# A decoder block on one core: who requests w_ada in the FFN, where b_ada is added, and the order of the first loads

**Profiler page.** How to read it: one execution, slowest core, us unless ns; L and a number is a source line. 1 busy time by engine, 2 the same in 40 slices (tenths; PEclk the granted TensorE clock), 3 DMA queues, 4 the chain that set the end, 5 groups by cost and what they waited for, 6 DMA issues and landing times.

```text
span 1715.1 us, 29228 instructions
## 1 busy us (share of the span) xinstructions
PE 1613.0 (94%) x11650; PEld 1503.3 (88%) x11650; DVE 1127.8 (66%) x1283; ACT 814.8 (48%) x1052; POOL 5.5 (0%) x10
## 2 busy tenths in 40 slices
PE   1999999998999999999996999999999999999997
PEld 1899998877999979999885999999999998788886
DVE  5677766886676778777545676677666666444444
ACT  4456775656244624434444445444444544344332
POOL 0000000000000000000000000000000000000000
PEclk9899999998899989999998999999999999999999
DMA  8899987874248968886654576666666666455553
GB/s 303 284 334 326 320 267 234 288 247 139 79 153 289 324 223 291 296 288 239 217 191 146 173 240 224 219 221 212 217 229 223 196 194 200 152 190 196 195 187 132
DMA packets 196858, 389.32 MB, mean 227 GB/s; under 512 B 18445, under 2 KB 31503, under 8 KB 196007
## 3 DMA queue, kind: packets, MB, share of 16 engines
q1 hardware_dynamic: 196775, 388.17, 67.7%
HBM read 386.02 MB, written 2.10 MB: 226 GB/s over the span
## 4 chain that ended last, share of the span: by engine, by line
PE 70%; DVE 12%; DMA 7%; issue 5%; ACT 4%; DVEq 1%; SPq 1%; ACTq 0%; POOL 0%
PE ps L550 13%; PE ps L554 13%; PE ps L552 13%; PE ps L579 8%; PE ps L577 8%; PE ps L578 8%; DMA ada<-in_w_ada 7%; DVE w_lo L1238 3%; ACT w_hi L897 2%; DVE acc L1272 2%; PE ps L736 2%; DVE conv_a L1633 1%; DVE acc L1261 1%; PE ps L633 1%; DVE conv_v L1633 1%
## 5 line engine op out<-in xcount | busy, mean ns | idle before, releaser
L1238 DVE TENSOR_TENSOR w_lo<-raw,w_hi 128x1024 fp32r<-128x1024 f32 x530 | 624.8, 1221 | 466.7 <-ACT w_hi L897 465.4
L897 ACT ACTIVATE w_hi<-raw 128x1024 fp32r<-128x1024 f32 x530 | 531.9, 1051 | 707.0 <-PE ps L554 479.5
L550 PE MATMUL ps<-h2t,w_hi 128*128 128x256 f32 x1408 | 393.0, 279 | 17.8 <-DVE w_lo L1238 17.8
L554 PE MATMUL ps<-h2t,w_lo 128*128 128x256 f32 x1408 | 389.9, 277 | 0.0
L552 PE MATMUL ps<-h2t,w_hi 128*128 128x256 f32 x1408 | 389.9, 277 | 0.0
L550 PE MATMUL ps<-ht,w_hi 128*128 128x256 f32 x1152 | 326.3, 283 | 4.5 <-DVE ht L1324 4.0
L552 PE MATMUL ps<-ht,w_hi 128*128 128x256 f32 x1152 | 322.5, 280 | 0.0
L554 PE MATMUL ps<-ht,w_lo 128*128 128x256 f32 x1152 | 322.4, 280 | 0.0
L550 PEld LDWEIGHTS ps<-h2t,w_hi 128*128 128x128 f32 x1408 | 264.4, 188 | 20.8 <-DVE w_lo L1238 20.8
L552 PEld LDWEIGHTS ps<-h2t,w_hi 128*128 128x128 f32 x1408 | 265.1, 188 | 0.0
L554 PEld LDWEIGHTS ps<-h2t,w_lo 128*128 128x128 f32 x1408 | 264.3, 188 | 0.0
(11 more groups left out here) (259 smaller groups left out, 1978.2 us busy)
## 6 DMA issues: line engine op xcount, KB each, us to landing
ada<-in_w_ada SPq DMA_DIRECT2D x192, 512.0 KB, 6.4
raw<-in_w_ffn_up SPq DMA_DIRECT2D x176, 512.0 KB, 4.6
raw<-in_w_in SPq DMA_DIRECT2D x168, 512.0 KB, 5.1
raw<-in_w_ffn_down SPq DMA_DIRECT2D x88, 512.0 KB, 4.0
raw<-in_w_branch_b SPq DMA_DIRECT2D x32, 512.0 KB, 5.0
raw<-in_w_mix_out SPq DMA_DIRECT2D x32, 512.0 KB, 4.3
raw<-in_w_branch_a SPq DMA_DIRECT2D x16, 512.0 KB, 5.6
raw<-in_w_q_up SPq DMA_DIRECT2D x12, 256.0 KB, 3.9
```

What stands on the lines that cost most here:

```text
L550: mm(o, w_hi[:, s, k, cols], moving[:, kt, 0], start=opens, stop=False, skip_group_check=True)
L554: ins = mm(o, w_lo[:, s, k, cols], moving[:, kt, 0], start=False, stop=stop, skip_group_check=True)
L897: A(w_hi[:, slot], raw[:, slot], ACT.Copy).then_inc(hi_done, 1)
L1238: V.tensor_tensor(w_lo[:, slot], raw[:, slot], w_hi[:, slot].bitcast(F32), ALU.subtract)\
```

**Old kernel.**

| what | value |
|---|---|
| time, median of 3 runs | 1722.73 us (1721.78 to 1725.47) |
| profiled execution: its own time, and its span | 1716.92 us, 1715.1 us |
| busy: TensorE, VectorE, ScalarE | 94%, 66%, 48% of the span |
| DMA | 389.32 MB, mean 227 GB/s |
| granted clock of TensorE, mean | 0.977 |
| chain that ended last, by engine | PE 70%, DVE 12%, DMA 7% (all of `w_ada`), issue 5%, ACT 4% |

**Computes.**

```python
mod = (silu(c) @ w_ada + b_ada)            # six parts of 2048
shift_m, scale_m, gate_m, shift_f, scale_f, gate_f = split(mod, 6)
h = rmsnorm(x, g_pre_mix) * (1 + scale_m) + shift_m
z = h @ w_in                               # 2048 x 11088; then the MLA and GLA branches
y = merged @ w_mix_out
x = x + gate_m * rmsnorm(y, g_post_mix)
h = rmsnorm(x, g_pre_ffn) * (1 + scale_f) + shift_f
u = h @ w_ffn_up                           # 2048 x 11264; then a causal depthwise conv of width 3
a, val = split(conv(u), 2)
f = (gelu(a) * val) @ w_ffn_down           # 5632 x 2048
x = x + gate_f * rmsnorm(f, g_post_ffn)
```

**Patch.**

- FFN: ScalarE, on its own DMA queue, requests the units of `w_ada`, behind the splits j = 4 and j = 8 of each half of a group; VectorE uses the four units at four spread places of the group (three units stood between the splits of the first half before, the fourth behind two more splits).
- `b_ada` for `gate_m` and `gate_f`: one row is put by DMA into row 0 of the `acc` that GpSimd cleared, and the four matmuls of one row in `gate_rows` are gone.
- Start: positions and `x` (in two halves) are requested ahead of all of `w_ada`, and the first weights behind all 16 units.
- Start: the first chunk of `h` is made in two halves of two k-tiles (the sums over `acc`, `mod`, high part, low part), and the first pair of the first product has an order of its own, all that needs the first half ahead of the rest. The later chunks are made in halves as well.

```diff
                 small(rows[dst0:dst0 + n, 0, :], as_rows(v), first_rows_loaded)
             sp.dma_start(fixed[:], const_f).then_inc(const_loaded, 16)
-            for a in range(3):
-                load_ada(a)
             sp.dma_start(pos_i[:], positions[0:1, :].to_broadcast([P, S])).then_inc(pos_loaded, 16)
-            sp.dma_start(x_tok[:], x[0].rearrange("(t p) d -> p t d", p=P)).then_inc(x_loaded, 16)
-            for a in range(3, 14):
+            for t in range(NT):
+                sp.dma_start(x_tok[:, t], x[0, t * P:(t + 1) * P, :]).then_inc(x_loaded[t], 16)
+            for a in range(16):
                 load_ada(a)
             load_pair(0)
-            for a in range(14, 16):
-                load_ada(a)
             load_pair(1)
...
+                if k == MOD_3 + 4:
+                    sp.wait_ge(acc_zero, 1)
+                    sp.dma_start(acc[0:1, :], b_ada[0:1, 2 * D:3 * D]).then_inc(bias_loaded, 16)
...
-                    for b in range(4):
-                        c0 = 2 * D + b * UC
-                        sp.dma_start(brow_m[32 * b:32 * b + 1, :], b_ada[0:1, c0:c0 + UC]).then_inc(post_loaded, 16)
+                if k == MOD_4 + 6:
+                    sp.wait_ge(acc_zero, 2)
+                    sp.dma_start(acc[0:1, :], b_ada[0:1, 5 * D:6 * D]).then_inc(bias_loaded, 16)
...
-            u0, a0 = 2 * FFN, 5 * ADA_BLOCK
-
-            def ffn_loads(g, with_ada):
-
+            u0 = 2 * FFN
+            with sp.Fori(0, FF // UC) as g:
                 for part in range(2):
                     for j in range(8):
                         load_unit(u0 + 16 * g + 8 * part + j, (u0 + j) % RING,
                                   two_kt(w_ffn_up, 256 * j, part * FF + UC * g))
-                        if with_ada and 8 * part + j in (9, 11, 13, 15):
-                            n = (j - 1) // 2
-                            sp.wait_ge(ada_used, a0 + 4 * g + n)
-                            sp.dma_start(ada[:, 3], w_ada[bass.ds((2 * g + n // 2) * P, P), bass.ds(5 * D + n % 2 * AC, AC)])\
-                                .then_inc(ada_loaded[3], 16)
-
-            with sp.Fori(0, 8) as g:
-                ffn_loads(g, True)
-            with sp.Fori(8, 11) as g:
-                ffn_loads(g, False)
-            for b in range(4):
-                c0 = 5 * D + b * UC
-                sp.dma_start(brow_f[32 * b:32 * b + 1, :], b_ada[0:1, c0:c0 + UC]).then_inc(bias_f_loaded, 16)
...
+            def first_pair(moving):
+
+                for j in range(2):
+                    pe.wait_ge(lo_done, j + 1)
+                    pe.wait_ge(h_lo, j + 1)
+                    for b in range(2):
+                        for f in range(2):
+                            o = ps[:, b, f * S:(f + 1) * S]
+                            cols = slice((2 * b + f) * P, (2 * b + f + 1) * P)
+                            for k in range(2):
+                                kt = 2 * j + k
+                                mm(o, w_hi[:, j, k, cols], moving[:, kt, 0], start=f == 0 and kt == 0, stop=False,
+                                   skip_group_check=True)
+                                mm(o, w_hi[:, j, k, cols], moving[:, kt, 1], start=False, stop=False,
+                                   skip_group_check=True)
+                                ins = mm(o, w_lo[:, j, k, cols], moving[:, kt, 0], start=False, stop=kt == 3,
+                                         skip_group_check=True)
+                        if j == 1:
+                            ins.then_inc(tile_ready, 1)
...
                 pe.wait_ge(ada_used, KT * (q + 1))
                 if q:
-                    pe.wait_ge(mod_ready, q)
-                for i in range(8):
-                    c0 = (q % 2) * AC + i * P
-                    ins = mm(ps[:, 4, i:i + 1], acc[:, c0:c0 + P], ones[:, 0:1], start=True, stop=True)
-                ins.then_inc(mod_psum, 1)
+                    pe.wait_ge(mod_ready, 2 * q)
+                for half in range(2):
+                    for i in (2 * half, 2 * half + 1, 4 + 2 * half, 5 + 2 * half):
+                        c0 = (q % 2) * AC + i * P
+                        ins = mm(ps[:, 4 + 3 * half, i:i + 1], acc[:, c0:c0 + P], ones[:, 0:1], start=True, stop=True)
...
-            def gate_rows(used, brow):
+            def gate_rows(used):
 
                 pe.wait_ge(ada_used, used)
                 for b in range(4):
                     cols = slice(b * UC, (b + 1) * UC)
-                    mm(ps[:, 4 + b, :], ones[:], acc[:, cols], start=True, stop=False)
-                    row = slice(32 * b, 32 * b + 1)
-                    ins = mm(ps[:, 4 + b, :], ones[row, :], brow[row, :], start=False, stop=True)
+                    ins = mm(ps[:, 4 + b, :], ones[:], acc[:, cols], start=True, stop=True)
                 ins.then_inc(gate_row, 1)
 
             def lat_sums():
 
...
-            act.wait_ge(x_loaded, 16)
             for t in range(NT):
+                act.wait_ge(x_loaded[t], 16)
                 A(junk[:], x_tok[:, t], ACT.Square, accum_out=stat[:, t:t + 1]).then_inc(ssq_x, 1)
                 act.wait_ge(ssq_x, t + 1)
...
-            for k in (0, 1):
-                split_pair(k)
-            input_hi(0)
+            split(0, 0, total[0], None, 0)
+            input_hi(0, 0)
+            split(1, 1, total[1], None, 0)
+            input_hi(0, 1)
+            split_pair(1)
...
+                def load_ada(n):
+
+                    act.wait_ge(ada_used, a0 + 4 * g + n)
+                    nc.scalar.dma_start(ada[:, 3], w_ada[bass.ds((2 * g + n // 2) * P, P), bass.ds(5 * D + n % 2 * AC, AC)])\
+                        .then_inc(ada_loaded[3], 16)
+
                 for part in range(2):
                     for j in range(4, 10):
                         split_ffn(part, j)
+                        if with_ada and j in (4, 8):
+                            load_ada(2 * part + j // 8)
                     for n in range(4):
                         tap(part, n)
                     for j in (10, 11):
                         split_ffn(part, j)
                     for b in range(2):
                         gelu(b) if part == 0 else hidden_hi(b)
+
+            with act.Fori(0, 8) as g:
+                ffn_group(g, True)
+            with act.Fori(8, FF // UC) as g:
+                ffn_group(g, False)
...
-                if isinstance(kt, int) and kt == 0:
+                if isinstance(kt, int) and kt == 0 and a // ADA_BLOCK != 3:
...
-            def take_first_mod(q):
-
-                dve.wait_ge(mod_psum, q + 1)
+            def take_first_mod(q, half):
+
+                dve.wait_ge(mod_psum, 2 * q + half + 1)
+                c0 = 4 * q + 2 * half
                 for n in range(2):
-                    own.mark(V.tensor_tensor(mod[:, n, 4 * q:4 * q + 4], ps[:, 4, 4 * n:4 * n + 4],
-                                             vec[:, V_BADA + n * KT + 4 * q:V_BADA + n * KT + 4 * q + 4], ALU.add))
+                    own.mark(V.tensor_tensor(mod[:, n, c0:c0 + 2], ps[:, 4 + 3 * half, 4 * n + 2 * half:4 * n + 2 * half + 2],
+                                             vec[:, V_BADA + n * KT + c0:V_BADA + n * KT + c0 + 2], ALU.add))
                 own.wait()
-                V.scalar_tensor_tensor(mod[:, 1, 4 * q:4 * q + 4], mod[:, 1, 4 * q:4 * q + 4], 1.0,
-                                       vec[:, V_GPRE + 4 * q:V_GPRE + 4 * q + 4], ALU.add, ALU.mult).then_inc(mod_ready, 1)
-                dve.wait_ge(mod_ready, q + 1)
-
-            def input_f(q):
+                V.scalar_tensor_tensor(mod[:, 1, c0:c0 + 2], mod[:, 1, c0:c0 + 2], 1.0,
+                                       vec[:, V_GPRE + c0:V_GPRE + c0 + 2], ALU.add, ALU.mult).then_inc(mod_ready, 1)
+                dve.wait_ge(mod_ready, 2 * q + half + 1)
+
+            def input_f(q, half):
 
                 dve.wait_ge(xt_copied, 8)
-                for i in range(4):
+                for i in range(2 * half, 2 * half + 2):
                     kt = 4 * q + i
                     ins = V.tensor_scalar(h_f[:, i], xn_t[:, kt], mod[:, 1, kt:kt + 1], mod[:, 0, kt:kt + 1],
                                           ALU.mult, ALU.add)
                 ins.then_inc(h_ready, 1)
 
-            def input_lo(q):
-                dve.wait_ge(h_hi, q + 1)
-                dve.wait_ge(h_ready, q + 1)
-                V.tensor_tensor(ht[:, 4 * q:4 * q + 4, 1], h_f[:], ht[:, 4 * q:4 * q + 4, 0].bitcast(F32), ALU.subtract)\
+            def input_lo(q, half):
+                dve.wait_ge(h_hi, 2 * q + half + 1)
+                dve.wait_ge(h_ready, 2 * q + half + 1)
+                kts = slice(4 * q + 2 * half, 4 * q + 2 * half + 2)
+                V.tensor_tensor(ht[:, kts, 1], h_f[:, 2 * half:2 * half + 2], ht[:, kts, 0].bitcast(F32), ALU.subtract)\
                     .then_inc(h_lo, 1)
...
+            angles()
+            dve.wait_ge(c_ready, 1)
             for a in range(16):
-                if a == 2:
-                    angles()
```

(108 more changed lines are left out.)

**After the run.** Change in run time: -2.5%.

| | before | after |
|---|---|---|
| time, median of 4 executions each | 1723.93 us (1721.78 to 1725.47) | 1682.01 us (1676.34 to 1684.77) |
| ratio, 95% interval | | 0.9753 [0.9721, 0.9786] |
| profiled execution, its span | 1716.92 us, 1715.1 us | 1676.34 us, 1674.5 us |

The kernel is 42 us faster in the medians, 40.6 us in the two profiled executions.

The account below looks back on a forecast made before the run. TensorE was taken as the limit in the FFN's first product only where VectorE hands it split weights in time. Terms 23 + 8 + 4 = 35 us, 33 counted, gave 1690 us, range 1681 to 1705 us.

Parts of the forecast that it names:

- the matmuls of one row: Sums of acc for gate_m and gate_f: dropping four bias matmuls at each place saves about 4.2 us each, together 8 us.
- the FFN's units of `w_ada`: FFN's first product: earlier requests and spread uses end nearly all w_lo waits, 2.9 us in each of 8 groups, 23 us.
- the feared loss: FFN groups with w_ada: second queue takes weights' bandwidth, ScalarE waits, 47 to 50 us each, about 1735 us; slower chance 0.03.
- The start: Before the first product: weights behind the w_ada units and h in halves begin it 5 us earlier, counted as 4 us.
- The fear that the loads could not keep the lead: At the start: part of the 5 us may be lost, loads being close to the queue's best; so 4 us.

**Why the prediction was right, and where its terms were off.**

The forecast was 1690 us (1681 to 1705), faster; measured were 1682.0 us, ratio 0.9753 [0.9721, 0.9786]. The direction and the main cause were right, and the gain was 42 us where 33 were counted on. One term was mis-sized by half: the matmuls of one row.

**The main cause: the FFN's units of `w_ada`.** The prediction said that VectorE stands at units of `w_ada` that are requested only when the one before was used, that the splits of the weights stand behind it, and that about 23 us of TensorE's time would come back. The traces show just this: VectorE's waits at the landing of `w_ada` in the FFN's first product fell from 40.0 us to none, TensorE's waits for the low parts from 17.8 us to 2.7 us, and the first product took 487.6 us in place of 506.1, 18.5 us less. With this part alone undone the kernel took 1702.6 us, 20.6 us more than the 1682.0 of the changed one. The term, 8 times 2.9 us, was 4.7 us too high for three reasons. The first eight groups of before took 46.86 us on average, not 47.00 each (1.1 us). A group of after takes 44.29 us, not 44.1 (1.5 us): one without `w_ada` takes 43.73 us, where 43.4 had been worked out from the counts of recorded matmuls, and 0.6 us is added at the place behind the two products of `hidden` (the activated half times the other), 0.34 us of it a wait of TensorE, where the prediction left 0.7 us. And two of the eight groups took 45.33 us, at a slower pace of TensorE that the prediction did not know of (2.1 us; see the last section).

**Not the queue.** The change has ScalarE issue the requests. With the uses at the new places and the requests made by SyncE in the queue of the weights, a group took 44.28 us and the kernel 1684.2 us, ratio 0.9786 [0.9764, 0.9809], which overlaps the changed kernel's. What counts is where the uses stand: all go through one slot, a piece takes 4.0 us (requests of ScalarE) to 6.5 us (all those of SyncE) to land in the median, and before, all four uses stood in one half of the group, where VectorE waited for their landing (23 waits in the eight groups). The change moved the uses apart and further behind their requests; which of the two is worth how much was not tried by itself. On the queue, the Trainium skill says in "DMA: Bandwidth & Descriptors", section "Issuing engines are not separate DMA queues", that transfers started by different engines run on the same 16 DMA engines, and that starting them on several saves only the time to issue. This trace agrees with it: 44.28 and 44.29 us.

**Not the feared loss.** The prediction's strongest way to a loss was that the second queue takes bandwidth from the weights and that groups grow to 50 us. It did not come: the DMA share in a group went from 0.68 to 0.73, and TensorE waited at most 0.34 us for the low parts.

**The step that was mis-sized: the bias rows.** `acc` is summed over the partitions at two places, for `gate_m` and for `gate_f`, and before, each had four one-row matmuls to add `b_ada`. The prediction took 4.2 us at each place, the time of four such matmuls, 8 us together. In the traces the stretches that begin with these sums became 10.5 and 6.5 us shorter, 17.0 us. With the one-row matmuls alone put back the kernel took 1699.0 us, 17 us more than without. Two things had been left out. First, the sums with 128 rows are faster when no one-row matmul stands between them: they take 0.86 us each, where either kind took 1.05 in the mixture. At a clock of 0.99 to 1.00 the sums with one-row matmuls take 8.4 us and those without 3.6 us, so the two places are worth 9.6 us. Second, the granted clock: in the profiled execution before it was 0.80 in the 10.8 us of the first sums, 0.60 in the 7.2 us behind them (39 matmuls, where after 65 fit into 7.15 us) and 0.73 in the 6.1 us behind the second; a granted clock between 0.5 and 1.0 is a stretch partly at 1.2 and partly at 2.4 GHz. After, it is 1.00 in all three. From these shares some 13.4 us stood at the lower level, of which half, 6.7 us, is lost: an estimate, which leaves 0.7 us of the 17.0 open.

TensorE was busy throughout these sums when the clock fell. Its last wait ahead of the first ones was 0.51 us and ended 5.7 us before them; the changed kernel has the same wait at the same distance and kept its clock. With two one-row matmuls for each bank the clock was low from the end of the sums on at both places (0.59 in 8.0 us and 0.54 in 7.0 us) and the mean clock was 0.968 to 0.975 in all ten executions; with four 128-row sums for each bank, a longer stretch, it was 1.00 behind both and the mean 0.979 to 0.981 in all six. The Trainium skill ("TensorE: Matmul & The Clock Gate", section "What's actually happening") says that the gate lies at half or at full rate by how busy the array has been recently; the two levels agree with these traces (matmuls of 256 columns every 0.21 and every 0.113 us). The same page of the Trainium skill, section "Why this matters for your kernels", names idle gaps between bursts of matmuls as what drops the clock mid-kernel; here the clock fell without such a gap, as the engine was busy all through the sums. The fall does not come in every execution: with the one-row matmuls put back, the profiled execution kept its clock at both places and took 1689.2 us, the four others 1698.0 to 1700.2 us at a lower mean clock (0.976 to 0.977 against 0.979). A mean clock does not say where it was low, so that these four lost it at the same places is likely and not shown.

The fall should have been seen ahead. The prediction read a row of 2.00 us at 632.8 us as two one-row matmuls. It is one, in two passes, and it took about twice the 1.05 us that the others took a few microseconds earlier. A matmul that takes twice the time of an equal one is here a matmul at half the clock, and what stands behind it pays as well.

**The start.** Counted as 4 us, measured 5.3 us. In the two traces, about 2.8 us of it lie ahead of the last use of `w_ada` (by 40.1 us, was 42.9), where the order of the loads was changed, and 2.6 us behind it, where the first half of `h` is made (7.7 us from there to the first product before, 5.1 after). The landing at 40.2 us that the prediction went by was that of the last unit but one; the last landed at 41.5 us. The fear that the loads could not keep the lead was unfounded: the lead was still 5.3 us at 228 us, with 334 GB/s in the first 67 us of the product. Which of the two halves of this term is worth how much was read from the traces and not tried by itself.

The sum of the profiled executions: 18.5 + 17.0 + 5.3 - 0.2 = 40.6 us, which is all of the difference. The prediction's: 23 + 8 + 4 = 35 us, cut to 33. An excess of almost 5 us in one term hid half of the lack of 9 us in another, and that was luck.

**What to carry to other kernels.**

Where an in-order engine serves the critical path and also consumes a side stream through one slot, spread the uses so that each stands further from the last than a piece takes to land; here the queue that carried the request made no difference (44.28 and 44.29 us a group). A matmul of one row cost TensorE as much as one of 128 rows here (1.05 us for either in the mixture, 0.86 us for full ones alone) and in some executions the clock of what follows, so a bias is better put into the buffer that is summed anyway. When rows of equal matmuls differ by a factor of two in their time, price the stretch behind them as well.

**What the runs showed that was not expected.**

TensorE has two paces at a granted clock of 1.00. Groups of the FFN's first product, of 384 matmuls and the same small wait, took 44.29 us or 45.34 us (43.95 or 45.00 us busy), and groups without `w_ada` 43.73 us or, in the kernel with the FFN's part undone, 44.75 us; the matmuls follow one another every 0.113 or every 0.118 us for a whole stretch. In the timeline of the slower groups of after the pace changes at the 0.34 us wait and changes back with the next group's first matmul; the same wait in other groups changed nothing. What decides is not shown. Executions of the changed kernel lie between 1676 and 1685 us at the same mean clock (0.979 to 0.980), and such stretches may be a part of that, which was not measured.

The clock also fell behind other sums, in some executions. The sums for `mod`, with one column of ones as the moving side, stand in every kernel here. In the trace with the one-row matmuls put back the clock was 0.51 from 805 to 810 us, behind 32 of these, with TensorE busy all the time from 795 us on. With the one-row matmuls doubled it was 0.59 from 812 to 816 us behind the same sums, and with the requests made by SyncE 0.51 from 229.7 to 236.5 us behind 16 of them, which followed a wait of 0.75 us. In the trace of the changed kernel it was 1.00 behind the same sums. What decides is not shown.
